# Prompt and sample attention of a hybrid decoder step interleaved in slots, with matmuls on four column tiles

**Profile.** One profiled execution on the slowest core, in us unless ns is written; L12 is line 12 of the kernel. 1 busy time (PEld: TensorE's weight loads), 2 busy tenths in 40 slices (PEclk: granted clock), 3 DMA queues, 4 the chain that ended last, 5 costly groups with the idle time before them and its releaser, 6 DMA issues.

```text
span 2624.5 us, 34102 instructions
## 1 busy us (share of the span) xinstructions
PE 2349.7 (90%) x13630; PEld 2007.8 (77%) x13630; DVE 1180.7 (45%) x1696; ACT 856.9 (33%) x1314; POOL 132.4 (5%) x149
## 2 busy tenths in 40 slices
PE   7999898879999999899678889898499999999991
PEld 5775533559999998799567667676499999999991
DVE  1335312042322322566568833302265656656574
ACT  0123311032211212433244413101355555555553
POOL 2000000000000000000023310000200000000001
PEclk9999999889999999899878889899599999999995
DMA  4205256066313321122145522113356766777665
GB/s 130 80 1 165 65 173 201 12 237 238 105 55 81 87 67 49 48 80 82 47 138 149 165 91 64 48 49 96 108 197 216 240 218 221 243 228 240 212 227 168
DMA packets 298948, 349.17 MB, mean 133 GB/s; under 512 B 10951, under 2 KB 253911, under 8 KB 298795
## 3 DMA queue, kind: packets, MB, share of 16 engines
q1 hardware_dynamic: 285574, 299.67, 36.5%
q0 software_dynamic: 12768, 47.49, 4.9%
q10 hardware_dynamic: 504, 0.60, 0.1%
HBM read 299.87 MB, written 47.85 MB: 132 GB/s over the span
## 4 chain that ended last, share of the span: by engine, by line
PE 83%; DVE 7%; ACT 3%; DMA 3%; issue 2%; POOL 1%; SPq 0%; POOLq 0%; DVEq 0%; ACTq 0%
PE ps L722 19%; PE ps L931 16%; PE ps L1194 9%; PE ps L1176 8%; PE ps L948 8%; PE ps L1178 6%; PE ps L907 2%; PE ps L862 2%; PE ps L1179 1%; DMA ring<-cs_rows 1%; PE ps L741 1%; PE ps L736 1%; PE ps L1016 1%; PE ps L822 1%; PE ps L811 1%
## 5 line engine op out<-in xcount | busy, mean ns | idle before, releaser
L722 PE MATMUL ps<-xT,ring 128*128 128x288 f32 (+1 forms) x1184 | 296.9, 414 | 12.7 <-issue 6.5
L722 PEld LDWEIGHTS ps<-xT,ring 128*128 128x128 f32 (+1 forms) x1184 | 225.9, 191 | 82.1 <-issue 10.0
L1176 PE MATMUL ps<-xgs,blk_hi 128*128 128x384 f32 x1232 | 245.8, 338 | 2.8 <-DVE xgs L2110 2.8
L1176 PEld LDWEIGHTS ps<-xgs,blk_hi 128*128 128x128 f32 x1232 | 220.8, 189 | 3.5 <-issue 3.0
L2105 DVE TENSOR_TENSOR blk_lo<-arena,blk_hi 128x2048 fp32r<-128x2048 f32 (+1 forms) x98 | 197.6, 2023 | 33.1 <-ACT blk_hi L1509 33.1
L1798 DVE TENSOR_TENSOR fw_l<-ring,fw_h 128x1024 fp32r<-128x1024 f32 (+1 forms) x60 | 79.8, 1332 | 288.7 <-ACT fw_h L1353 288.7
L1353 ACT ACTIVATE fw_h<-ring 128x1024 fp32r<-128x1024 f32 (+1 forms) x60 | 68.8, 1149 | 405.2 <-PE ps L931 333.5
L722 PE MATMUL ps<-arena,ring 128*128 128x288 f32 x768 | 191.7, 414 | 9.0 <-DVE arena L2025 7.3
L1194 PE MATMUL ps<-blk_hi,hs 128*128 128x512 f32 x704 | 193.7, 393 | 0.0
L722 PEld LDWEIGHTS ps<-arena,ring 128*128 128x128 f32 x768 | 148.9, 194 | 51.9 <-DVE arena L2025 8.1
L1178 PEld LDWEIGHTS ps<-xgs,blk_lo 128*128 128x128 f32 x1408 | 182.5, 192 | 0.0
(11 more groups left out here) (447 smaller groups left out, 3647.1 us busy)
## 6 DMA issues: line engine op xcount, KB each, us to landing
arena<-in_moe_w SPq DMA_DIRECT2D x76, 1024.0 KB, 5.5
ring<-in_moe_w SPq DMA_DIRECT2D x50, 1024.0 KB, 5.4
ring<-in_ssd_w_in SPq DMA_DIRECT2D x48, 512.0 KB, 4.6
ring<-in_ffn_w SPq DMA_DIRECT2D x44, 512.0 KB, 5.2
ring<-in_cache_k SPq DMA_DIRECT2D x64, 256.0 KB, 3.0
arena<-in_cache_v SPq DMA_DIRECT2D x64, 256.0 KB, 3.0
arena<-in_moe_w SPq DMA_DIRECT2D x24, 512.0 KB, 4.1
sorted_x<-ring POOLq DMA_DIRECT2D x1, 10752.0 KB, 36.7
```

Of the source, the lines that this page charges most:

```text
L722: last = mmul(ps[0:M, bank + 2 * j + h, 0:HALF], slot[:, k, j * P:j * P + M], X[:, k0 + k, HALF * h:HALF * (h + 1)], start=(k0 + k == 0), ...
L1176: mmul(o[:, 0:2 * CAP], wh[:, k, :], xgs[:, k, :, :].rearrange("p u n -> p (u n)"), start=(k == 0), stop=False)
```

**Starting point.**

| what | value |
|---|---|
| median of 3 runs | 2624.99 us (2621.8 to 2630.84) |
| the profiled execution's own time | 2625.98 us |
| its span in the profile | 2624.5 us |
| granted PE clock, mean | 0.935 of full |
| PE, PEld busy | 2349.7 us (90%), 2007.8 us (77%) |
| DVE, ACT, POOL busy | 1180.7 (45%), 856.9 (33%), 132.4 us (5%) |
| prompt attention on PE | 206.38 to 286.12 us |
| sample attention on PE | 286.12 to 486.79 us |
| output projection on PE | 486.79 to 552.16 us |

**Computes.**

```python
# prompt: 512 tokens in blocks of 256, up to 3 past blocks chosen: all are, so this is causal attention
p = softmax(q @ k.T / 8 + causal); out = p @ v
# sample: 8 pages of 128 cached keys per sequence = 4 blocks of 256; the best 3 by q . mean(k) are kept
s = q @ mean(k_block); keep top 3 of 4; p = softmax([q @ k_kept.T / 8, q @ k_own.T / 8 + causal]); out = p @ v
```

**Modification.** Attention becomes a loop of 21 slots on every engine. In slot s (s < 16) the sample side handles quad s; the prompt side handles item p = s - 3 (`LAG` = 3), where an item is now a pair of heads hp = p % 4 with query tile p // 4, so 16 items of two heads. Softmax and values of sample pair pr come in slots 6, 10, 14, 18 (`soft_pr`), its turn back two slots later (`back_pr`).

- **Scores of a prompt item**: two heads in banks 0 and 1, single-buffered; the query operand `qz` has all 128 rows, with the other head's half zero. POOL fills `qz` (two copies per item) and does the normalising product in place of DVE.
- **Quad scores**: `qa[t]` has 32 columns (two sequences x 16 query rows of head pair t). The four strips t go to four column tiles of 32 output partitions, so a quad is four matmuls 128x32 by 512 columns, accumulated over the two sequences, not over t. Sample values: for each of nine chunks, four matmuls 128x32 by 128 columns on the four column tiles.
- **Prompt values**: the two heads of an item alternate between two column tiles of 64.
- **Keys**: bank 4 for even t (ACT copies), bank 7 for odd t (DVE copies), one bank each.
- **One bank for turns** (2) and **one for outputs** (3), in an order fixed by `TURNS` and `OUTS`.
- Raw sample scores are copied to SBUF by ACT (`raw_out`) and reduced and exponentiated there.
- **Before the slots**: the token-major turns are spread between the last projection units; units 7, 8 and 9 use the same banks and wait for the copies. K quads load as their ring slot comes free, values of pair 0 after `lru_end`.
- **After**: the output projection's weights load into the arena (`w_l2`) after slot 14, the FFN's into the ring after slot 18; ACT's first FFN conversions wait for the last output unit.
- POOL makes `expand` with 16 selects in place of 4.

```diff
@@ sync
-            sp.wait_ge(used, SLOTS + C_L2)
-            for pr in range(DEC_B // 2):
...
+            def k_load(n):
+                if n < 4:
+                    sp.wait_ge(used, SLOTS + 7 + n)
+                else:
+                    sp.wait_ge(kt_mm, 4 * (n - 4) + 4)
...
+            def v_load(pr, j):
+                if pr == NR - 1:
+                    sp.wait_ge(kt_mm, 4 * (NA - 4 + j) + 4)
+                elif pr:
+                    sp.wait_ge(out_mm, OUTS["pv_s", pr - 1] + 1)
+                else:
+                    sp.wait_ge(dve_step.sem, dve_step["lru_end"])
...
+            for n in range(NA):
+                k_load(n)
+                if n in (0, 10, 14, 15):
+                    for j in range(4):
+                        v_load((0, 10, 14, 15).index(n), j)
+            sp.wait_ge(out_mm, OUTS["pv_s", NR - 2] + 1)
@@ gpsimd
+            for s in range(NA):
+                pool.wait_ge(rc_ok, s + 1)
+                for hh in range(2):
+                    pool.tensor_tensor(pp[s % 2][hh][:, 0:w], pp[s % 2][hh][:, 0:w], rc.broadcast_to([P, w]), ALU.mult).then_inc(pn_ok, 1)
+                if s + 4 < NA:
+                    pool.wait_ge(sc_mm, s + 1)
+                    q_zeroed(s + 4)
@@ tensor
+            def scores(s):
+                pe.wait_ge(qz_ok, s + 1)
+                if s:
+                    pe.wait_ge(ex_ok, s)
+                for hh in range(2):
+                    mmul(ps[:, hh, 0:w], qz[:, s % 4, hh, :], proj[:, 4 + hp, 0:w], start=True, stop=False)
+                    last = mmul(ps[:, hh, w - P:w], ident[:], qk_mask[:], start=False, stop=True)
...
+            def quad_scores(n):
+                pe.wait_ge(kt_act, 2 * n + 2)
+                pe.wait_ge(kt_dve, 2 * n + 2)
                 for t in range(AT):
+                    last = mmul(ps[32 * t:32 * t + 32, 5 + half, :], qa[t][:, pr, b2, :], kt[n % 2][:, t, :], start=(b2 == 0), stop=(b2 == 1))
...
+            def weighted_s(pr):
+                    for c in range(NPAGES + 1):
+                        for t in range(AT):
+                            last = mmul(ps[32 * t:32 * t + 32, 3, b2 * P:(b2 + 1) * P], p_sT[:, c, 32 * t:32 * t + 32], v,
+                                        start=(c == 0), stop=(c == NPAGES))
...
+            for s in range(NA + 5):
+                p = s - LAG
+                if now:
+                    keys(s, 0)
+                    keys(s, 1)
+                if 0 <= p < NA:
+                    scores(p)
+                if back_pr(s) is not None:
+                    back(back_pr(s))
+                if pr is not None:
+                    turn_s(pr, 0)
+                if now:
+                    keys(s, 2)
+                    keys(s, 3)
+                if pr is not None:
+                    turn_s(pr, 1)
+                if 2 <= p < NA + 2:
+                    weighted(p - 2)
+                if pr is not None:
+                    turn_s(pr, 2)
+                if before_:
+                    turn(p - 1, 0)
+                if now:
+                    quad_scores(s)
+                    if s % 4 == 3:
+                        own_scores(s // 4)
+                if before_:
+                    turn(p - 1, 1)
+                if pr is not None:
+                    weighted_s(pr)
@@ scalar, one slot
+                keys_out(s, 0); turned_s(pr, 0); keys_out(s, 2); turned_s(pr, 2); turned(p - 1)
+                exps(p); exps_s((s - 5) // 4); raw_out(s // 4, 0 or 1); heads_out(pr)
@@ vector, one slot
+                keys_out(s, 1); sums(p - 1); normalise_s(pr); largest(p); back_out(back_pr(s)); keys_out(s, 3)
+                turned_s(pr); weighted_out(p - 2); turned(p - 1); block_stats(s // 4, 0); choose(s // 4 - 1)
```

More of the change, by code:

```diff
@@ L424, in _ @@
             sp.wait_ge(in_pages, 16)
-            sp.wait_ge(used, SLOTS + C_L2)
-            for pr in range(DEC_B // 2):
[L427 to L434, removed]
-                        for pg in range(QUAD):
-                            at_page = (2 * pr + q // 2) * NPAGES + (q % 2) * QUAD + pg
-                            page = sp.value_load(pages[0:1, at_page:at_page + 1], min_val=0, max_val=NPOOL - 1)
-                            dst, here = ((k_pages, k_in[q]), (v_pages, v_in[q // 2]))[which]
-                            sp.dma_start(dst[q][:, pg, :], cache[0][page].rearrange("t h d -> t (h d)")).then_inc(here, 16)
@@ new lines, in weighted @@
+            def weighted(s):
+                hp, qt = pair_of(s)
+                pe.wait_ge(tp_up, TURNS["w", s, 1] + 1)
+                if OUTS["pv", s]:
+                    pe.wait_ge(out_up, OUTS["pv", s])
+                for c in range(qt + 1):
+                    for hh in range(2):
+                        r = 64 * hh
+                        last = mmul(ps[r:r + 64, 3, 0:P], v_tok[:, c, hp * P + r:hp * P + r + 64], ppt[:, hh, c * P:(c + 1) * P],
+                                    start=(c == 0), stop=(c == qt))
+                last.then_inc(out_mm, 1)
@@ new lines, in own_scores @@
+            def own_scores(pr):
+                pe.wait_ge(out_up, OUTS["own", pr])
+                for b2 in range(2):
+                    for t in range(AT):
+                        mmul(ps[32 * t:32 * t + 32, 3, 0:NS], qa[t][:, pr, b2, :], proj[:, 4 + t, SEQ:T], start=(b2 == 0), stop=False)
+                for t in range(AT):
+                    last = mmul(ps[32 * t:32 * t + 32, 3, 0:NS], expand[:, pr, 32 * t:32 * t + 32], seq_maskT[:], start=False, stop=True)
+                last.then_inc(out_mm, 1)
@@ L1343, in _, with keys_out @@
-            act.wait_ge(kv_out, 64)
+                f(dst[0:NS, NCH, (n % 4) * P:(n % 4 + 1) * P], ps[0:NS, TOK_BANK[n] + 1, 0:P], ACT.Copy).then_inc(kvt_up_a, 1)
+            l1(6)
+            act.wait_ge(dve_step.sem, dve_step["lru_end"])
+            for n in range(7, 10):
+                l1(n)
+                tokens(2 * n - 14)
+                tokens(2 * n - 13)
+            tokens(6)
+            tokens(7)
+            def keys_out(s, t):
+                if t == 0 and s >= 2:
+                    act.wait_ge(qs_mm, s - 1)
+                act.wait_ge(kt_mm, 4 * s + t + 1)
+                f(kt[s % 2][:, t, :], ps[:, 4, :], ACT.Copy).then_inc(kt_act, 1)
```

561 lines of the change are left out of this document (314 added, 247 removed).

**Forecast.** PE was taken to bound the kernel (83% of the chain of waits). Attention: 120 us of PE work, 28 of waits and 4 for the clock, 152 us, ending 129 us earlier: 2626 - 129 = 2497 us, range 2474 to 2545.

**Effect.** Faster: a run takes 5.0% less time than it did.

The changed kernel takes 2494.19 us (median of 4 runs, 2488.26 to 2498.45), the kernel before beside it 2623.65 us (4 runs, 2621.8 to 2630.84). The ratio is 0.950, with a 95% interval of 0.9473 to 0.9527. Forecast were 2497 us and a range of 2474 to 2545. The profiled execution took 2498.45 us with a span of 2496.8 us, 127.7 us less than the span before.

The account below looks back on a forecast made before the run.

Parts of the forecast that it names:

- The four tiles: Quad scores and sample values: four column tiles overlap by a factor of 4, giving 14.2 and 15.8 us.
- Rival 1: Quads and values: four tiles run only two at a time; +29.6 us, 2527 us; chance 0.14.
- rival 3: Quads and values: the small tiles do not overlap at all; +89 us, 2586 us; chance 0.07.
- rival 4: Quads and values: each column tile change drains the array; 2667 us, slower from about 0.09 us per change; chance 0.03.
- PE's terms: Attention: PE's work after the change, summed by kind of record at full clock, with 10.8 us for tile-shape changes; 120 us.
- The waits: PE's waits within the attention slots: first slots, block choice 6 us, `turn_s` 6 us, last slots 12 us; 28 us together.
- The clock: First attention slots: PE idle for a third of their time may lower the granted clock; 4 us added.
- Rival 2: Attention: gaps in the slots keep PE's clock low, at 1.2 GHz; +90 us, 2587 us; chance 0.07.
- The tail: Start of slot 15 to the end of attention: 40 us against 28 of work, +12 us of waits.
- SP: Page loads beside attention: 1.06 us to issue a page, K15 ready about 6 to 9 us early.
- Rival 5: Attention slots: SP's page issue paces them at 1.38 us per page; +10 us, 2507 us; chance within the forecast's 0.69.
- The signs: Profile after: output unit near 358 us, quad about 0.9 us; wrong if slots at w = 256 and 384 exceed 7 us.

Follow-up runs that it names:

- e6: Changed kernel with prompt scores on 64-row operands instead of zero-padded ones, each head's score product followed by its mask; 2508.87 us, ratio 0.956.
- e9: Changed kernel with DVE's two large reductions of the block choice moved ahead of the copy of the turned probabilities; 2489.86 us, ratio 0.947.
- e1: Changed kernel with all prompt items run after the sample's sixteen slots (LAG 18 instead of 3); 2539.77 us, ratio 0.967.
- e3: Changed kernel with sample value products ordered tile by tile, all 18 chunks of one column tile before the next; 2534.35 us, ratio 0.965.
- e5: Changed kernel with prompt scores on 64-row operands on two row tiles, both score products ahead of both masks; 2492.93 us, ratio 0.950.

**Why the prediction was right, step by step.**

**The four tiles.** This was the step on which everything hung, taken as a factor of 4 between bounds of 2 and 4. It measured 4.1 for the quad (3.52 / 0.86) and 3.9 for the values (0.109 / 0.028). Rival 1 (two at a time, 2527), rival 3 (none, 2586) and rival 4 (a drain at each change of tile, 2667) are out: four records start within 20 ns. The argument from the earlier trace rows, that the second record of one tile did not hold back the other, was the right reading. The estimate from the Trainium skill, "TensorE: Matmul & The Clock Gate", section "Measured speedup vs the span model", which carried its 2.38x for three tiles to 3.2 for four and 2505 us, does not agree with this trace: 0.86 us per quad. Rival 4's side remark is off: with 98 us of lost overlap the change would be slower from (129 - 98) / 480 = 0.065 us per tile change on, not from 0.09.

**PE's terms.** Forecast and measured: a quad 0.88 and 0.86; a pair's values 3.95 and 4.07; a 512-wide item's scores 2.22 and 2.17; eight transposes 0.93 and 0.92 (316.60 to 317.52). All four came within 3%. The sum was 120 us at full clock plus 4 for the clock, 124; PE was busy for 127.5. The price of a shape change, 0.15 us each way, held for the 72 of the sum, which are changes of column tiles. By the starts of the records around L1003, entering the four tiles costs 0.12 us (0.202 to the first record instead of 0.110, then 0.134 instead of 0.109) and leaving them 0.17 (0.224 instead of 0.109, then 0.164 instead of 0.110). A change of rows is dearer, 0.19 us in e6.

**The waits.** 28 us were forecast and 28.4 are there, but not all in their places; that the sums agree to half a microsecond is partly luck. Slots 0 to 2 take 13.28 us (12.6 forecast). The choice was to cost 2 us each in slots 4, 8 and 12; it costs one slot later, since the copy that queues behind it is the next slot's first, and e9 took back 2.4, 2.1 and 1.2 us of slots 5, 9 and 13, 5.7 in all, clock included, where the term was 6 for waits alone. `turn_s` was to cost 6 us; L987 waits 4.6 for the normalised rows and 1.6 for its turns. Not foreseen at all: 3.8 us of L953 before the value product of a prompt item, for DVE's copy of the turned-back heads (L1926), which shares the output bank. Slots of 128, 256 and 384 columns without anything special in them took 4.9 to 5.1, 5.8 to 5.9 and 6.4 to 7.0 us (4.7, 5.2 and 6.25 forecast).

**The clock.** 4 us were put on slots 0 to 2, where PE is idle for a quarter of the time. There the granted clock is 1.00. It went down in slot 5 (0.79), after the single wait of 2.05 us, in slots 9 and 10 (0.88 and 0.95), after one of 1.76 us, and in the tail (316.60 to 360.01: 0.94), where 512-column records of L930 at 331.96 take twice their time. The size was about right (4 us, against at most 6 by the clock of 0.96 over the stage) and the place was wrong: gaps of 0.25 and 0.88 us in each of slots 0 to 2 did no harm, waits of about 2 us in slots 5 and 9 did. The length of a wait does not settle it: in e9 PE waits 1.75 us before 321.73 and the clock is 1.00 from 321.5 to 330.0. Rival 2 (the clock stays low, 2587) is out. The Trainium skill, same page, section "PE-mode transpose", would have the full clock not engage for transposes; in slots 0 to 2, where over half of PE's work is L919's transposes, the clock is 1.00 and eight of them last 1.09 us with the 0.27 us of the last one, 0.12 us from start to start, so the trace does not bear that out.

**The tail.** This is the term that was mis-sized: 40 us from slot 15 on, 43.4 measured, with 10.7 us of idle time (12 forecast) and 32.7 us busy (28). It makes up 3.4 of the 3.9 us by which attention is longer than the forecast 152; the low clock in it is part of why.

**SP.** Forecast: K15 ready 6 to 9 us early. Issued by 306.4, plus the 3 us that a page takes to land, and read at 316.6: 7 us early. Rival 5 is out for this kernel; in e1, where sample slots take 4.4 us alone, it appears as the 5.1 us wait for a V page.

**The front.** Slots start at 204.12, forecast 205.7. The end of attention was forecast at 357.7 and is 360.0. The sum was made against the profiled execution: 2.3 us more to the end of attention and 0.9 less behind it give the 1.4 by which the profiled run, 2498.45, is above 2497. That it lies 4 us above its median is the spread of the runs, which the forecast had no term for. The low end of the range takes 18 us for half of the waits, where half of 28 is 14; that moves it by 4 us, far from the result.

**The signs.** The output projection starts at 360.01 (358 forecast), the quad takes 0.86 us and K15 lands in slot 14, as forecast. Two signs missed: the clock is below 0.9 in slots 5 and 9, and SP is not idle before most key quads, since its queue issues pages from 248.77 to 325.07 with pauses of under 1 us. And one sign of being wrong was badly put. Slots at w = 256 (7 to 10) take 8.4 us each in the mean and at 384 (11 to 14) 8.8, over the 7 us named; but the prediction's own 64 us for slots 7 to 14 are 8 each. The sign makes sense only for slots with nothing special in them, and these took 7.0 us at most.

**What to carry to other kernels.**

When an operand fills a quarter of the array's columns, put the four in turn in the program's innermost loop: that order alone was worth 39 us here, and past some three records of one tile nothing was pulled ahead. Zero-pad a 64-row operand rather than alternate with 128-row ones; row tiles pay for their changes of shape only where the records are long (1.61 us against 2.17 for an item of 512 columns, 0.97 against 0.89 for one of 128). Then look for the wait that a burst of small DVE operations causes: it is paid twice here, once as idle time and once in the clock, and moving a piece of the burst (1.2 us of work) into DVE's own gap in three slots gave back 5.7 us in these slots and 6.7 in attention, in one trace each.

**What was not expected of the hardware.**

- Four column tiles of 32 run at the full factor: records of different tiles start 6 to 7 ns apart and each lasts as long as alone (0.43 us for 512 columns).
- TensorE reaches past some three records of a busy tile for one of a free tile, not further (e3: the next tile's first record starts right behind the 15th of 18), at 128 columns. At other widths it wasn't tried.
- A change between 64-row and 128-row operands costs 0.19 us, and it shows on the records on both sides of it: a 64-row record of 512 columns takes 0.52 us instead of 0.43 (e5), the 128-row mask record behind one 0.213 instead of 0.110 (e6). Inside a stream of one shape the 64 rows cost nothing extra: the eight 64-row transposes of L1298 in the changed kernel (64 columns, at 2252.01) start 0.06 us apart in between, half of the 0.11 of 128 columns, with 0.11 behind the first and 0.15 behind the last.

```profile
2252.01 0.71 PE L1298 MATMUL ps<-ident,ring 64*128 64x64 f32 x8
```

- One wait of 2.05 us (slot 5) went with a granted clock of 0.79 over the slot, while slots 0 to 2, with 3.4 us of idle time in shorter pieces, kept 1.00, and so did e9 behind a wait of 1.75 us.
